# Conformer LayerNorm sums on one core: a float32 product with ones replaced by two rounded products of a high and a low part

## The diff under test

`stat` on the two Conformer sums is replaced by `stat_split`. It needs the sum in two parts, and makes them in place of the spare scratch tile: ScalarE casts the sum to fp32r (`sum_hi`), VectorE subtracts that from the sum (`sum_lo`), overwriting it. `onesr` is an fp32r copy of `ones`, made once by GpSimd at the start. The pieces of the mean move from in front of `k` = 2, 3, 5 to in front of `k` = 3, 4, 6. The copy of the squares' sum stands in ScalarE's order in front of `silu_z(3)`.

```diff
+        eR = {i: at(f"eR{i}", [P, EW], F32R, rE + i * EW * 4) for i in (4, 5)}
...
+        onesr = at("onesr", [P, P], F32R, cpos[0])
...
             pool.wait_ge(s_ones, 4)
+            nc.gpsimd.tensor_copy(onesr[:], ones[:]).then_inc(s_ones, 1)
...
+            def stat_split(l, op, hi, lo, which=(0, 1, 2)):
+
+                for f, c, n in [p for i, p in enumerate(pieces(l, op)) if i in which]:
+                    piece_wait(f)
+                    mmul(tbank(f, n), onesr[:], hi[:, c:c + n], start=True, stop=False)
+                    mmul(tbank(f, n), onesr[:], lo[:, c:c + n], start=False, stop=True).then_inc(t_done, 1)
...
                 def mean_inside(k):
-                    if k in (2, 3, 5):
-                        pe.wait_ge(s_csum, 6 * l + 1)
-                        stat(l, O_CMEAN, e[4], ((2, 3, 5).index(k),))
+                    if k in (3, 4, 6):
+                        pe.wait_ge(s_ones, 5)
+                        pe.wait_ge(s_tlo, 2 * l + 1)
+                        stat_split(l, O_CMEAN, eR[5], eR[4], ((3, 4, 6).index(k),))
...
                 def var_inside(k):
                     if k >= 1:
-                        pe.wait_ge(s_csum, 6 * l + 2)
-                        stat(l, O_CVAR, e[5], (k - 1,))
+                        pe.wait_ge(s_tlo, 2 * l + 2)
+                        stat_split(l, O_CVAR, eR[4], eR[5], (k - 1,))
...
+                def sum_hi(k, src, dst, c0, w):
+                    act.wait_ge(s_csum, 6 * l + k)
+                    fn(eR[dst][:, c0:c0 + w], e[src][:, c0:c0 + w], ACT.Copy).then_inc(s_thi, 1)
+
                 silu_z(0)
                 silu_z(1)
                 silu_z(2)
+                sum_hi(1, 4, 5, 0, T)
                 mean(O_CMEAN, KW)
                 squares(20 * l, [cv[:, i, :T] for i in range(KW)])
+                sum_hi(2, 5, 4, 0, T)
                 silu_z(3)
...
                 dve.sem_inc(s_csum, 1)
+
+                def sum_lo(k, src, dst, c0, w):
+                    dve.wait_ge(s_thi, 2 * l + k)
+                    tt(eR[src][:, c0:c0 + w], e[src][:, c0:c0 + w], eR[dst][:, c0:c0 + w].bitcast(F32),
+                       ALU.subtract).then_inc(s_tlo, 1)
+
+                sum_lo(1, 4, 5, 0, T)
                 dve.wait_ge(s_mean, 3 * l + 1)
...
                 dve.wait_ge(s_lacc, 20 * l + KW)
                 dve.sem_inc(s_csum, 1)
+                sum_lo(2, 5, 4, 0, T)
```

More of the change, by code:

```diff
@@ L421, in build @@
         ones = small("ones", [P, P])
+        onesr = at("onesr", [P, P], F32R, cpos[0])
+        cpos[0] += P * 4
         vec = small("vec", [P, DEPTH, NV])
@@ L532, in build @@
         s_csum = sem("ln_sum")
+        s_thi = sem("ln_sum_hi")
+        s_tlo = sem("ln_sum_lo")
         s_dev = sem("ln_deviation")
```

## What the kernel has to compute

```python
hc = c_a * jax.nn.sigmoid(c_g)
hc = _depthwise_conv(hc, w_cdw) + b_cdw
hc = jax.nn.silu(_layer_norm(hc, cln_g, cln_b))     # mean and variance over the 512 channels
br_c = (hc * jax.nn.silu(z_c)) @ w_pc + b_pc
```

## The kernel as it stood

| | |
|---|---|
| median of 3 runs | 2654.07 us (2652.09 to 2654.86) |
| profiled execution | 2653.29 us |
| its span | 2651.5 us |
| TensorE matmul busy | 2605.3 us, 98% |
| VectorE, ScalarE, GpSimd busy | 1761.3, 855.4, 1021.0 us |
| granted TensorE clock, mean | 0.995 |
| DMA | 220.48 MB, 83 GB/s mean |

### Profiler output for the unedited kernel

The page is one execution under the profiler, slowest core; times in us unless marked ns, Lnnn a source line. Parts: engine busy times, 40 slices in busy tenths (PEclk is TensorE's granted clock), DMA queues, the critical chain, the costliest instruction groups (busy, mean ns, idle before and its releaser), DMA issues.

```text
span 2651.5 us, 32561 instructions
## 1 busy us (share of the span) xinstructions
PE 2605.3 (98%) x13236; PEld 2154.1 (81%) x13236; DVE 1761.3 (66%) x1849; ACT 855.4 (32%) x1272; POOL 1021.0 (39%) x883
## 2 busy tenths in 40 slices
PE   7999999999999999999999999999999999999997
PEld 5888888888887888888888788888888888887786
DVE  4656666665119988847657865777773299885756
ACT  2334444444100000035314433555553000005324
POOL 4631221122244233334476773221224455553560
PEclk8999999999999999999999999999999999999999
DMA  6111111111255110124343512010112211113442
GB/s 267 40 66 43 48 50 40 43 48 51 84 211 189 40 40 33 40 80 152 133 149 124 190 41 76 33 48 32 44 44 84 80 48 48 48 51 133 136 133 87
DMA packets 75748, 220.48 MB, mean 83 GB/s; under 512 B 8528, under 2 KB 13904, under 8 KB 74576
## 3 DMA queue, kind: packets, MB, share of 16 engines
q1 hardware_dynamic: 55008, 181.95, 20.1%
q10 hardware_dynamic: 20592, 36.46, 3.7%
HBM read 173.29 MB, written 45.09 MB: 82 GB/s over the span
## 4 chain that ended last, share of the span: by engine, by line
PE 92%; DVE 5%; ACT 1%; issue 1%; DMA 1%; ACTq 0%; POOL 0%; DVEq 0%; SPq 0%
PE PS L830 52%; PE PS L1018 21%; PE PS L1059 6%; PE PS L1083 6%; PE PS L1070 5%; DVE cv L1905 1%; DVE e L1969 1%; PE PS L904 1%; PE PS L910 1%; DVE e L1978 1%; DVE Z L2089 0%; PE PS L925 0%; DMA vec<-vecs 0%; DVE Ul L1732 0%; PE PS L1046 0%
## 5 line engine op out<-in xcount | busy, mean ns | idle before, releaser
L692 POOL CAST wh<-wraw 128x512 fp32r<-128x512 f32 (+1 forms) x394 | 324.3, 823 | 952.6 <-PE PS L830 609.8
L694 POOL TENSOR_TENSOR wl<-wraw,wh 128x512 fp32r<-128x512 f32 (+1 forms) x394 | 569.7, 1446 | 31.5
L1905 DVE SCALAR_TENSOR_TENSOR cv<-hc,vec,cv 128x1024 f32<-128x1024 f32 x360 | 435.7, 1237 | 8.8
L830 PE MATMUL PS<-Uh,wh 128*128 128x512 f32 (+1 forms) x1536 | 429.4, 376 | 9.2 <-ACT Uh L1277 6.3
L830 PE MATMUL PS<-Ul,wh 128*128 128x512 f32 (+1 forms) x1536 | 421.6, 371 | 4.1 <-DVE Ul L1732 4.1
L830 PE MATMUL PS<-Uh,wl 128*128 128x512 f32 (+1 forms) x1536 | 422.7, 371 | 0.0
L1870 DVE TENSOR_TENSOR PTl<-PS,PTh 128x512 fp32r<-128x512 f32 x328 | 226.9, 692 | 242.8 <-ACT PTh L1396 241.4
L1018 PE MATMUL PS<-Uh,wh 128*128 128x512 f32 (+1 forms) x960 | 357.6, 372 | 2.5 <-POOL wl L694 1.5
L1018 PE MATMUL PS<-Ul,wh 128*128 128x512 f32 (+1 forms) x960 | 357.5, 372 | 0.0
L1018 PE MATMUL PS<-Uh,wl 128*128 128x512 f32 (+1 forms) x960 | 357.5, 372 | 0.0
L1396 ACT ACTIVATE PTh<-PS 128x512 fp32r<-128x512 f32 x328 | 196.3, 598 | 434.3 <-PE PS L1070 433.9
(11 more groups left out here) (171 smaller groups left out, 3562.3 us busy)
## 6 DMA issues: line engine op xcount, KB each, us to landing
wraw<-w SPq DMA_DIRECT2D x156, 512.0 KB, 3.4
graw<-stg ACTq DMA_DIRECT2D x88, 256.0 KB, 2.0
wmB<-wmod SPq DMA_DIRECT2D x32, 512.0 KB, 6.7
e<-graw SPq DMA_DIRECT2D x24, 640.0 KB, 3.9
wraw<-w SPq DMA_DIRECT2D x48, 256.0 KB, 4.0
e<-graw SPq DMA_DIRECT2D x24, 512.0 KB, 3.6
wmA<-wmod SPq DMA_DIRECT2D x8, 1024.0 KB, 17.1
hL<-hT_in SPq DMA_DIRECT2D x8, 640.0 KB, 19.6
```

The costliest lines, as they stand in the source:

```text
L692: nc.gpsimd.tensor_copy(hi[:, s], wraw[par][:, s]).then_inc(whi[par], 1)
L694: nc.gpsimd.tensor_tensor(lo[:, s], wraw[par][:, s], hi[:, s].bitcast(F32), ALU.subtract).then_inc(wsplit[par], 1)
L830: ins = mmul(PS[:, at + c:at + c + m], w[:, k * P:(k + 1) * P], x[:, k, c0 + c:c0 + c + m], start=(first and a == 0), stop=(last and a == 2))
L1905: ins = stt(cv[:, i, c0:c0 + n], hc[:, i, CPAD * who + c0 + tap:CPAD * who + c0 + tap + n], vec[:, l, wt:wt + 1], cv[:, i, c0:c0 + n], ALU ...
```

## Expected

TensorE, busy 98%, was taken as the bound. Wait +4.1, variance -1.0, clock +1.8, layer 1 +0.1 and -0.8 gave +4.2 us on 2653.29; with 0.8 for the median, 2658.3 us, range 2653.5 to 2661.5.

## Timing with the edit

New time over old: 1.0022, so close to no change.

The changed kernel takes 2660.01 us (median of 16 runs, 2657.42 to 2661.76) against 2654.24 us (16 runs, 2652.09 to 2658.92): +5.8 us, ratio 1.0022, 95% interval 1.0015 to 1.0029, so +4.0 to +7.7 us. Forecast were +4.2 us and 2658.3 us, range 2653.5 to 2661.5. The profiled execution took 2661.69 us with a span of 2659.9, 1.7 above the median.

What follows compares the result with a forecast made beforehand.

Steps and rivals of the forecast that it cites:

- The bound and the saving: Both layers: TensorE bounds; fp32r pairs save 0.40 us per 512-token piece, 0.20 per 256, 3.6 us in all.
- rival of products at 0.13 us: Both layers: a 512-wide product in a stream costs about 131 ns, total +3.3 us, 2657.4; chance 0.03.
- The mean's new wait: Mean's first piece at `k` = 3: split sum ready before TensorE, by 0.7 us in layer 0, 0.6 in layer 1.
- The deciding term: Layer 0: the copy in front of `silu_z(3)` delays job `q` = 1 from 1176.3 to 1180.4, +4.1 us.
- No second stall follows: Layer 0, gates: first gate product ends at 1184.5, before job `q` = 2 needs its slot at 1187.4; no further wait.
- The clock: Behind layer 0's 5 us gap: TensorE's clock falls to the low level for 3.9 us, costing +1.8 us.
- the 3.48 us row: Idle stretch at the kernel's start, nearest in length to the gap; clock back 3.9 us after work resumed, priced 1.8 us.
- rival of a clock that stays low beyond 6.3 us: Layer 0, jobs `q` = 1 and 2: longer low clock, slower by over 0.2%; 8 us gives +6.1, 2660.2; chance 0.22.
- the second fall at the start: At 54.3 us: clock fell late, with TensorE already working; back 5.2 us after work resumed, a price of 2.4 us.
- Layer 1, the term that was mis-sized: Layer 1: job `q` = 1 starts at about 2406.0 after a 0.9 us wait; net +0.1 us.
- The last sum of squares, ended at 2403.2, ends at 2403.8: Layer 1, VectorE: the mean is 0.6 us later, so the last sum of squares ends 0.6 later.
- 0.72 for within it: Whole kernel: chance 0.72 that the time changes by no more than 0.2% (5.3 us), the limit of measurement.

Runs made afterwards that it cites:

- copy_only: The kernel before plus the copy of the squares' sum and its wait in front of `silu_z(3)`, read by nobody: 2659.89 us, ratio 1.0020.
- z_before_copy: The changed kernel with one line exchanged, `silu_z(3)` in front of the second `sum_hi`: 2653.40 us, ratio 1.0000.
- z_after_third: The changed kernel with `silu_z(3)` between the third and the fourth square, the copy where it was: 2654.83 us, ratio 1.0000.
- again: The changed kernel, unaltered, run and profiled once more: 2661.59 us, ratio 1.0025 against the kernel before.
- fill9: The changed kernel with 9 products, results overwritten, in front of job `q` = 1 of layer 0: 2659.38 us, ratio 1.0023.

## Looking back

### Why the prediction was right

- **The bound and the saving.** Two fp32r products take 0.46 us per piece in the chain of the changed kernel (0.23 and 0.24, rows below); the mean's and variance's pieces give -0.93 and -0.97 in layer 0 (forecast -1.0 each) and -0.77 and -0.79 in layer 1 (-0.8). The rival of products at 0.13 us is refuted.

```profile
1157.71 0.23 PE PS L922
1157.95 0.24 PE PS L923
...
1163.88 0.12 PE PS L922
1163.99 0.13 PE PS L923
```

- **The mean's new wait.** None in either layer, as forecast: `sum_lo(1)` ended at 1156.5, the first piece stood at 1157.55. In layer 1 it ended at 2398.7, 0.4 us ahead of the piece at 2399.1 (forecast 0.6).
- **The deciding term.** "Its start moves from 1176.3 to 1180.4: +4.1": measured +4.15; the wait, forecast as 5.1 from start to start, is 5.08 so measured (4.89 us of idle time). `copy_only` and `z_before_copy` show from both sides that the copy's place makes it.
- **"No second stall follows"** held in the changed kernel, and `z_after_third` shows why it held: the first stall had covered it. The prediction had priced that chain only behind the stall. With the order undone by one line (`z_before_copy`) 1.29 us of waiting behind the later mean and 0.57 us of this chain are left, so 6 to 8 us come back, and of the 3.4 us of saving only 1.05 show in the own steps.
- **The clock.** Forecast +1.8 from the start's rows, with 3.9 us at the low level; measured 2.55 us with 5.4 in the first profile, and 1.7 with 3.4 in `again` (in `copy_only` and `fill9` 1.7 too). The 0.46 us lost per microsecond fits both (2.5 and 1.6). That the 3.48 us row gave the size was partly luck: with the same gap of 4.9 us the stretch differed by 2 us between two executions. The rival of a clock that stays low beyond 6.3 us is refuted by all four. Its ground that the second fall at the start came "with TensorE already working" doesn't fit its row: TensorE is busy for 0.00 us of 54 to 55. No wait without a fall was set beside these rows; the 1.9 us one of the earlier trace rows was such in that trace, and had a fall behind it in five of thirteen.
- **Layer 1, the term that was mis-sized.** "It starts at about 2406.0, net +0.1": measured +0.72 in the changed kernel and +0.75 in `again`, with a wait of 1.33 us (1.5 from start to start, forecast 0.9). The step that failed is "The last sum of squares, ended at 2403.2, ends at 2403.8": on before's time scale (7.43 us taken off) it ended at 2404.5. It took the passes' old durations, but VectorE's last two sums took 3.09 us, where the earlier trace rows have 2.55, and a deviation ahead of them 1.42 instead of 1.22. The first of the two sums is the long one, 1.75 instead of 1.22. GpSimd splits weights at this moment, in the changed kernel (first row) and in before:

```profile
2407.95 1.60 POOL L699 TENSOR_TENSOR wl<-wraw,wh 128x256 fp32r<-128x256 f32 x1
```

```profile
2400.66 1.45 POOL L692 CAST wh<-wraw 128x256 fp32r<-128x256 f32 x1 [10.49 <-PE PS L830]
2402.19 1.60 POOL L694 TENSOR_TENSOR wl<-wraw,wh 128x256 fp32r<-128x256 f32 x1
```

GpSimd's busy time doesn't tell the two apart: it works beside nearly the whole of the sums in both. What differs is which began first. In the changed kernel the long sum began at 2408.87, 0.92 us into GpSimd's subtraction; in before the sum began 0.02 us ahead of GpSimd's cast. It is so in all thirteen profiles: in the nine with the mean's split the subtraction was 0.9 us old and the sum took 1.75 or 1.76 us; in the four without (the two of before, copy_only, delay32) the sum began first and took 1.22. GpSimd waits for TensorE, which is 0.8 us sooner there by its own saving on the mean, while the mean makes the sums later. The Trainium skill, GPSIMD Engine Reference, section Specifications, lists the SBUF interfaces as shared with VectorE, with contention for VectorE instructions with two SBUF inputs; these sums are such, and the rows agree. No run here moved GpSimd's work alone, so the cause is argued, not shown.
- **The sum.** With the measured terms: +4.15, the clock 2.55 (again: 1.66), the variance -0.97 (-0.96), layer 1 +0.02 (+0.07, with a forecast of -0.7), together +5.75 in the first profile and +4.9 in the second, against +4.2 forecast and +5.8 (4.0 to 7.7) measured. Layer 1 makes 0.7 of the difference in both, the clock 0.75 in the first and nothing in the second. The direction came out, and so did the range. That the own steps of one profile meet the +5.8 to a tenth is partly luck, as `again` shows (+4.9 beside +7.5). The result of 0.22% lies beyond the limit of 0.2%, so 0.72 for within it was too much; an error of 1.1 us in the terms, which layer 1's 0.7 made for the greater part, was enough to cross it. The prediction had put nearly all of its 0.25 for slower on the rival of a long low clock, and that rival's mechanism is not what brought it.

### What to carry to other kernels

A cast or copy that waits for another engine holds up everything behind it in its own engine's order; ask what stands there and which slot it frees. Here one copy of 1.3 us in front of a slot's last reader cost more than the ten cheaper products gave. When a stall is taken away, look for the one that it hid, before you count the gain, and give an idle gap of TensorE the price of the low clock behind it as well.

### What was not expected of the hardware

- The length of a wait does not say by itself whether the clock falls. The wait of 1.9 us near 1490 us had a fall behind it in 5 of 13 profiles, once and once not with the same kernel, and the two of 0.6 and 1.1 us ahead of 2640 in 3. Waits of 4.9, 3.02 and 2.81 us in front of `q` = 1 were followed by a fall each time (changed and again, copy_only, fill9), those of 1.3 and 0.7 us there and in layer 1 never. The cost behind the fall was 1.7 us in three profiles and 2.55 in a fourth, with the same 4.9 us gap as one of the three.
- The fall near 1490 us costs 1.3 to 1.6 us (1340 to 1538 in the table), and TensorE's steps from 1192 to 1340 us differ by up to 2.0 us between profiles, with the products in the same order. Single profiles of this kernel can't decide questions of 2 us; shifts product by product could.
- One VectorE pass of 128x1024 took 1.22 us where it began ahead of GpSimd's split (4 profiles, layer 1), and 1.76 where a GpSimd subtraction was already running (9 profiles).
